# Four layer norms done by token halves, with a ring of four weight-piece slots, in a two-layer decoder step

## What was changed

The last output stripes ahead of a norm (four after out0 and out1; the last two rows, in four pieces, after down0 and down1) run first for tokens 0 to 271, then for tokens 272 to 543. The norm runs once for each token half, with its own means, variance and reciprocal. The next product's first four stripes run for the first half and then for the second, in all eight PSUM banks; the second half's mean matmuls stand within the first of these half stripes, the first half's within the first half stripe of tokens 272 to 543 ahead of the norm. The ring becomes four slots of a high buffer and a raw buffer, and the low part is written over the raw piece; a load into a slot waits until TensorE is done with it. All eight rows of a half are centred by GpSimd. The final output is stored by halves, in eight transfers. The diff, cut to its core:

```diff
--- before.py
+++ after.py
-GEMMS = [("in0", 28, 28), ("out0", 8, 8), ("up0", 44, 44), ("down0", 24, 8),
-         ("in1", 20, 20), ("out1", 8, 8), ("up1", 44, 44), ("down1", 24, 8)]
+GEMMS = [("in0", 28, 28), ("out0", 8, 4), ("up0", 44, 44), ("down0", 24, 6),
+         ("in1", 20, 20), ("out1", 8, 4), ("up1", 44, 44), ("down1", 24, 6)]
...
+FULL = (4, 6, 4, 6)
+TOK = (slice(0, HT), slice(HT, T))
...
-        split = span(R, RING_AT, 4 * 1024).rearrange("p (s h n) -> p s h n", s=2, h=2)
-        raw_at = RING_AT + 4 * 1024
-        raw = [span(F, raw_at + (3 - s) * 1024, 1024) for s in range(4)]
+        piece_at = [RING_AT + (3 - s) * 2048 for s in range(4)]
+        raw = [span(F, at + 1024, 1024) for at in piece_at]
+        split = [(span(R, at, 1024), span(R, at + 1024, 1024)) for at in piece_at]
...
-                    sp.wait_ge(w_lo, n - 3)
+                    sp.wait_ge(pieces, n - 3)
...
-            for m in range(0, KC, 2):
-                sp.wait_ge(ln_hi, 24 + m + 2)
-                sp.dma_start(A["o_x"][:, m:m + 2, :], big[:, m:m + 2, :]).then_inc(out_done, 16)
-            sp.wait_ge(out_done, 16 * (KC // 2))
+            for h in range(2):
+                for m in range(0, KC, 2):
+                    sp.wait_ge(ln_hi, rows_at(3, h, m + 1))
+                    sp.dma_start(A["o_x"][:, m:m + 2, TOK[h]], big[:, m:m + 2, TOK[h]]).then_inc(out_done, 16)
+            sp.wait_ge(out_done, 16 * KC)
...
+            def half_stripe(bank, slot, ks, rhs, h, start, stop, ready=None, between=None, order=None):
+                order = order or range(ks)
+                for n, k in enumerate(order):
+                    if between and n == 4:
+                        between()
+                    if ready:
+                        ready(k)
+                    for w_part, v_part in ((0, 0), (0, 1), (1, 0)):
+                        mm = pe.matmul(ps[:, bank, 0:HT], split[slot][w_part][:, k * 128:(k + 1) * 128], rhs(k)[v_part][:, TOK[h]],
+                                       start=start and n == 0 and w_part + v_part == 0,
+                                       stop=stop and n == ks - 1 and w_part == 1)
+                return mm
+            def halves_first(name, r, rhs):
+                for h in range(2):
+                    pe.wait_ge(half_added, halves_added(r, h, FULL[r] if h == 0 else KC - 1))
+                    for s in range(4):
+                        if h == 0:
+                            pe.wait_ge(w_lo, PB[name] + (s + 1))
+                            if s < 2:
+                                pe.wait_ge(freed[s], SB[name])
+                            if s == 1:
+                                pe.wait_ge(half_added, halves_added(r, 1, 5) if FULL[r] == 4 else halves_added(r, 0, 7))
+                        ready = (lambda k: pe.wait_ge(ln_x, rows_at(r, h, k))) if s == 0 else None
+                        between = (lambda: norm_sums(r, 1)) if h == 0 and s == 0 else None
+                        mm = half_stripe(2 * s + h, s, KC, rhs, h, True, True, ready, between)
+                        if h:
+                            mm.then_inc(pieces, 1)
+            def out_product(name, r, rhs, ready, order=None):
+                for s in range(4):
+                    pe.wait_ge(w_lo, PB[name] + (s + 1))
+                    pe.wait_ge(freed[s % 2], SB[name] + s // 2)
+                    stripe(s % 2, s, KC, rhs, True, True, ready if s == 0 else None, order).then_inc(pieces, 1)
+                    if s == 1:
+                        shift_sum(r)
+                for h in range(2):
+                    for s in range(4):
+                        if h == 0:
+                            pe.wait_ge(w_lo, PB[name] + (s + 5))
+                            pe.wait_ge(freed[s % 2], SB[name] + 2)
+                        else:
+                            pe.wait_ge(half_added, halves_added(r, 0, s + 4))
+                        between = (lambda: norm_sums(r, 0)) if h == 1 and s == 0 else None
+                        half_stripe((0, 2, 1, 3)[s], s, KC, rhs, h, True, True, None, between, order).then_inc((half_pe, pieces)[h], 1)
+            def down_product(name, r, rhs):
+                layer = int(name[-1])
+                for n in range(20):
+                    m, part = n // 3, n % 3
+                    pe.wait_ge(w_lo, PB[name] + (n + 1))
+                    pe.wait_ge(hid_lo, FC * layer + (8, 16, FC)[part])
+                    if part == 0:
+                        pe.wait_ge(freed[m % 2], SB[name] + m // 2)
+                    stripe(m % 2, n % 4, (8, 8, 6)[part], lambda k: rhs(part * 8 + k), part == 0, part == 2).then_inc(pieces, 1)
+                    if n == 5:
+                        shift_sum(r)
+                for h in range(2):
+                    for n in range(20, 24):
+                        m, part = n // 3, n % 3
+                        if h == 0:
+                            pe.wait_ge(w_lo, PB[name] + (n + 1))
+                            if part == 0:
+                                pe.wait_ge(freed[m % 2], SB[name] + m // 2)
+                        between = (lambda: norm_sums(r, 0)) if h == 1 and n == 20 else None
+                        mm = half_stripe(2 * (m % 2) + h, n % 4, (8, 8, 6)[part], lambda k: rhs(part * 8 + k), h,
+                                         part == 0, part == 2, None, between)
+                        if h:
+                            mm.then_inc(pieces, 1)
+                        elif part == 2:
+                            mm.then_inc(half_pe, 1)
...
+            def mean_of_half(bank, row, h, start, stop):
+                return pe.matmul(ps[:, bank + h, 0:HT], K["mean_d"], row[:, TOK[h]], start=start, stop=stop)
+            def norm_sums(r, h):
+                pe.wait_ge(ln_sum, sums_at(r, KC - 2, h))
+                mean_of_half(4, ln_row(r, 0), h, True, False)
+                pe.wait_ge(ln_sqs, sums_at(r, KC - 2, h))
+                mean_of_half(6, ln_row(r, 2), h, True, False)
+                pe.wait_ge(half_added, halves_added(r, h, KC - 1))
+                mean_of_half(4, y[:, KC - 1, :], h, False, True).then_inc(ln_mean, 1)
+                pe.wait_ge(ln_sq, squares_at(r, KC - 1, h))
+                mean_of_half(6, square_row(r, KC - 1), h, False, True).then_inc(ln_var, 1)
...
-                if not (isinstance(n, int) and (n < 2 or n in (PB["out1"], PB["out1"] + 1))):
-                    act.wait_ge(pieces, n - 1)
-                act.activation(split[:, s % 2, 0, 0:size], raw[s][:, 0:size], ACT.Copy).then_inc(w_hi, 1)
...
+                def moments(h):
+                    act.wait_ge(ln_mean, 2 * r + h + 1)
+                    act.activation(shift[:, TOK[h]], ps[:, 4 + h, 0:HT], ACT.Square).then_inc(ln_dd, 1)
+                    act.activation(delta[:, TOK[h]], ps[:, 4 + h, 0:HT], ACT.Copy).then_inc(ln_delta, 1)
+                def deviation(h):
+                    act.wait_ge(ln_v, 2 * r + h + 1)
+                    row = ln_row(r, 1)[:, TOK[h]]
+                    act.activation(row, row, ACT.Sqrt, bias=eps[:, 0:1]).then_inc(ln_std, 1)
+                def out_high(h, *rows):
+                    for m in rows:
+                        act.wait_ge(ln_nrm, rows_at(r, h, m))
+                        act.activation((xhs if r < 3 else big)[:, m, TOK[h]], y[:, m, TOK[h]], ACT.Identity,
+                                       bias=K["ln_b"][:, 8 * r + m:8 * r + m + 1]).then_inc(ln_hi, 1)
...
+                if full == 4:
+                    hi(*next_piece(name, 4))
+                    square(4, 0)
+                    hi(*next_piece(name, 5))
+                    square(5, 0)
+                    square(6, 0)
+                    square(7, 0)
+                else:
+                    hi(*next_piece(name, 18))
+                    hi(*next_piece(name, 19))
+                    hi(*next_piece(name, 20))
+                    square(6, 0)
+                    hi(*next_piece(name, 21))
+                    square(7, 0)
+                moments(0)
+                deviation(0)
+                square(full, 1)
+                out_high(0, 0)
+                if full == 4:
+                    square(5, 1)
+                out_high(0, 1)
+                next_high(0)
+                out_high(0, 2, 3)
+                if full == 4:
+                    square(6, 1)
+                out_high(0, 4, 5)
+                square(7, 1)
+                next_high(1)
+                out_high(0, 6)
+                next_high(2)
+                out_high(0, 7)
+                moments(1)
+                deviation(1)
+                next_high(3)
+                out_high(1, *range(KC))
...
+                def add(m, h):
+                    if h == 0:
+                        ve.wait_ge(half_pe, halves_pe(r, m))
+                        ve.wait_ge(ln_w, 12 * r + 2 * (m - 2) + 2)
+                    else:
+                        ve.wait_ge(pieces, PB[name] + (m + 1) * pp)
```

(129 more changed lines are left out.)

200 lines of the change are left out of this document (88 added, 112 removed).

## The computation

```python
# 2 layers, 544 tokens (512 of a prompt, 32 of samples), D = 1024, DFF = 2816, fp32
for layer in range(2):
    mix = even_mixer(x) if layer == 0 else nsa(x)      # w_in, mixer, w_out
    x = layer_norm(ALPHA * x + mix, ln_mix_g[layer], ln_mix_b[layer])
    a, gate = split(x @ w_up)                           # D -> 2*DFF
    f = (gelu(causal_dwconv(a)) * gate) @ w_down        # DFF -> D
    x = layer_norm(ALPHA * x + f, ln_ffn_g[layer], ln_ffn_b[layer])

def layer_norm(x, g, b):
    mu = mean(x); var = mean(square(x - mu))
    return (x - mu) * rsqrt(var + EPS) * g + b
```

## Baseline

| quantity | value |
|---|---|
| time, median of 3 runs | 1911.7 us (1910.41 to 1914.77) |
| span of the profiled execution | 1913.2 us |
| TensorE matmul busy | 1778.6 us (93%) |
| TensorE weight load busy | 1600.7 us (84%) |
| VectorE busy | 985.1 us (51%) |
| ScalarE busy | 689.6 us (36%) |
| GpSimd busy | 369.9 us (19%) |
| share of the chain that ended last: TensorE / VectorE / ScalarE | 83% / 9% / 3% |

### Profiler output for the unedited kernel

One profiled execution on the slowest core, in us unless ns is written; L12 is line 12 of the kernel. 1 busy time (PEld: TensorE's weight loads), 2 busy tenths in 40 slices (PEclk: granted clock), 3 DMA queues, 4 the chain that ended last, 5 costly groups with the idle time before them and its releaser, 6 DMA issues.

```text
span 1913.2 us, 34978 instructions
## 1 busy us (share of the span) xinstructions
PE 1778.6 (93%) x13058; PEld 1600.7 (84%) x13058; DVE 985.1 (51%) x1476; ACT 689.6 (36%) x1212; POOL 369.9 (19%) x580
## 2 busy tenths in 40 slices
PE   8999998999999997997888899898978999999996
PEld 8999787999999997996555666575668899999996
DVE  3355567444443435224888663645634644444434
ACT  3222123333332223223777644443433333333222
POOL 0006233000000221001000244445514000000121
PEclk9999788999999998997999899999999899999998
DMA  7211031222223222241000187868742222222231
GB/s 276 88 67 56 34 114 52 89 88 88 88 85 94 85 90 99 86 133 55 1 1 1 52 290 230 296 191 274 258 146 75 71 88 88 88 88 87 81 91 47
DMA packets 89324, 206.17 MB, mean 108 GB/s; under 512 B 13289, under 2 KB 50698, under 8 KB 88466
## 3 DMA queue, kind: packets, MB, share of 16 engines
q1 hardware_dynamic: 71426, 145.00, 23.1%
q0 software_dynamic: 16800, 54.76, 8.4%
q10 hardware_dynamic: 1008, 5.16, 0.7%
HBM read 188.10 MB, written 16.76 MB: 107 GB/s over the span
## 4 chain that ended last, share of the span: by engine, by line
PE 83%; DVE 9%; ACT 3%; issue 2%; DMA 1%; SPq 1%; DVEq 0%; ACTq 0%; POOL 0%; POOLq 0%
PE ps L1341 62%; PE ps L706 3%; PE ps L707 3%; PE ps L818 2%; PE ps L650 2%; PE ps L636 2%; PE ps L709 2%; PE ps L710 1%; DVE rest L1053 1%; DMA slots<-in_slc_v 1%; SPq L490 1%; DVE slots L1987 1%; DVE slots L1068 1%; PE ps L1386 1%; PE ps L626 1%
## 5 line engine op out<-in xcount | busy, mean ns | idle before, releaser
L1341 PE MATMUL ps<-x_parts,piece_parts 128*128 128x272 f32 x6528 | 846.6, 293 | 38.3 <-DVE x_parts L1991 30.1
L1341 PEld LDWEIGHTS ps<-x_parts,piece_parts 128*128 128x128 f32 x6528 | 838.5, 192 | 47.0 <-issue 29.0
L1757 DVE TENSOR_TENSOR piece_parts<-ring,piece_parts 128x1024 fp32r<-128x1024 f32 (+1 forms) x200 | 243.8, 1219 | 613.0 <-ACT piece_parts L1579 613.0
L1579 ACT ACTIVATE piece_parts<-ring 128x1024 fp32r<-128x1024 f32 (+1 forms) x200 | 208.6, 1043 | 591.2 <-PE ps L1341 572.9
L1341 PE MATMUL ps<-big_parts,piece_parts 128*128 128x272 f32 x2176 | 336.4, 291 | 6.4 <-DVE big_parts L1206 6.4
L1341 PEld LDWEIGHTS ps<-big_parts,piece_parts 128*128 128x128 f32 x2176 | 298.9, 191 | 8.5 <-issue 8.1
L1341 PE MATMUL ps<-hidden_parts,piece_parts 128*128 128x272 f32 x704 | 145.2, 288 | 0.0
L920 ACT ACTIVATE chunk_hi<-slots 128x512 fp32r<-128x512 f32 x128 | 78.8, 627 | 154.2 <-PE ps L709 154.1
L1092 DVE TENSOR_TENSOR slots_low<-slots,chunk_hi 128x512 fp32r<-128x512 f32 x128 | 86.3, 690 | 69.8 <-ACT chunk_hi L920 69.4
L2130 POOL COPY slots<-slots 128x2 f32 (+1 forms) x44 | 21.6, 490 | 463.1 <-ACT slots L1717 463.1
L1341 PEld LDWEIGHTS ps<-hidden_parts,piece_parts 128*128 128x128 f32 x704 | 110.6, 188 | 0.0
(11 more groups left out here) (313 smaller groups left out, 1978.6 us busy)
## 6 DMA issues: line engine op xcount, KB each, us to landing
ring<-in_w_up SPq DMA_DIRECT2D x88, 512.0 KB, 3.4
ring<-in_w_in SPq DMA_DIRECT2D x48, 512.0 KB, 3.4
ring<-in_w_down SPq DMA_DIRECT2D x32, 512.0 KB, 3.5
slots<-in_cmp_k SPq DMA_DIRECT2D x128, 128.0 KB, 4.4
slots<-in_cmp_v POOLq DMA_DIRECT2D x128, 128.0 KB, 2.6
slots<-in_slc_k SPq DMA_DIRECT2D x128, 128.0 KB, 3.1
slots<-in_slc_v POOLq DMA_DIRECT2D x96, 128.0 KB, 4.4
ring<-in_w_out SPq DMA_DIRECT2D x16, 512.0 KB, 3.4
```

Of the source, the lines that this page charges most:

```text
L1341: mm = pe.matmul(ps[:, 2 * psum_set + h, 0:HT], split[:, slot % 2, w_part, k * 128:(k + 1) * 128], rhs(k)[v_part][:, h * HT:(h + 1) * HT], ...
L1579: act.activation(split[:, s % 2, 0, 0:size], raw[s][:, 0:size], ACT.Copy).then_inc(w_hi, 1)
L1757: ve.tensor_tensor(split[:, s % 2, 1, 0:size], raw[s][:, 0:size], as_f32(split[:, s % 2, 0, 0:size]), ALU.subtract).then_inc(w_lo, 1)
```

## Measured

The edit saved 1.5% of the run time.

The changed kernel takes 1885.35 us (median of 4 runs, 1884.04 to 1885.79) against 1913.21 us for the kernel before in the same job: ratio 0.9845, 95% interval 0.9828 to 0.9861, about 28 us or 1.5% faster. The profiled execution has a span of 1884.2 us.

What follows compares the result with a forecast made beforehand. TensorE was taken to bound the kernel in the products and starve at the four norms; gains of about 9, 11, 9 and 6 us sum to about 35 us, giving 1878 us, range 1865 to 1895.

Steps and rivals of the forecast that it cites:

- cover: At the inner norms: 10 to 12 us of second-half stripes over the first half's norm, 12 us of next-product stripes over the second's.
- The gain at the norms: At the three inner norms about 9, 11 and 9 us, and 6 at the end, about 35 us together.
- The end: After the last matmul only half a norm follows, some 15 us instead of 21.8, a gain of 6.
- what TensorE still loses at a norm: At each inner norm 8 to 10 us left: later first-half rows, splitting of the next pieces, start of the next product's evictions.
- The loss before: TensorE's loss at the three inner norms: about 16.5, 19 and 17 us, plus some 2 us each at a lower clock.
- three quarters of a stripe done in the gap: In the first and third norm gaps TensorE gets about three quarters of a 6.01 us stripe done, in the second a whole one.
- GpSimd's centring: At the norms, eight half rows on GpSimd take about 5.2 us a half, since four rows took 5.20 us.
- worst case: Waits bind each half's norm, GpSimd's centring slows VectorE's rows, TensorE waits out two nearly full norms: about 1930 us; slower 0.04.
- The splitting of the next pieces between rows: On ScalarE and VectorE at the norms, not covered, loads waiting for second-half stripes; part of the 8 to 10 us left.
- the list of what is left: Uncovered at a norm: first half's later rows (about 1 us each), next pieces' splitting, start of next evictions; 8 to 10 us.
- the sum: Gains of about 9, 11 and 9 us at the inner norms and 6 at the end, about 35 us in all.

## Looking back

### Why the prediction was right, and which of its terms were off

The change is faster by 28 us of 1913 (ratio 0.9845, interval 0.9828 to 0.9861), 1885.35 us where 1878 was forecast with a range of 1865 to 1895.

- **The main cause is cover, as forecast.** The idea was that TensorE works on the second half's output stripes while the first half's norm runs, and on the next product's first half stripes while the second half's runs. With only the first half's four mean matmuls moved behind the stripes, the kernel took 1921.24 us (one run), against 1915.7 us for the kernel before on that chip. With only the second half's means and rows put ahead of the next product, it took 1914.59 us, 0.9998 of the kernel before. Either cover alone leaves nothing of the gain: taking one away costs 8 to 12 us at an inner norm, without the means that moved. With one cover a norm in halves costs more than a whole one (44.6 to 46.8 us, where whole norms with the same ring took 42.4 to 43.0), and only both together bring the three inner norms from 43 us to 34 to 35 us (each with the next product's four stripes, 24 us of matmuls). Part of this is clock: at the first norm the granted clock of TensorE was 0.80 before and 0.95 after, worth some 3 us.

- **The gain at the norms was put too high: 9, 11, 9 and 6 us, 35 in all; they gave 5.6, 7.0, 6.5 and 6.1, 25 in all.** The end was right, where only half a norm follows the last stripe. At the inner norms the step that was off is what TensorE still loses at a norm, put at 8 to 10 us: it is 12 to 14 us, made of 9.8, 9.9 and 11.4 us in the norm stages and 1.8 to 3.7 us in the stages ahead of them, where the first half's means now stand. The 9.8 us at the first norm are 4.7 us of idle time, most of it waits for weight pieces, 3.4 us of the second half's means, and some 1.7 us by which the stripes ran longer at the lower clock. The loss before was put at 18.5, 21 and 19 us with 2 us each for the clock; the stages of 43.1, 43.0 and 43.7 us less 24.0 of stripes are 19.1, 19.0 and 19.7, so it was too high for the second norm. (The first was counted with three quarters of a stripe done in the gap; the trace has 30 of its 48 matmuls.)

- **The term within it that was mis-sized is GpSimd's centring.** It was put at 5.2 us a half, which fits under the cover. At the first norm the first half's took 7.5 us and the second half's 8.54 us, and beside it VectorE's row operations took 1.0 us, against 0.49 us once it was over. With the centring cut to 16 of 272 columns (the rest left out) the kernel took 0.977 of the kernel before, 14 us less, and the inner norms 29.7 to 30.5 us; what TensorE loses at a norm is then 7.5 to 9.3 us, about the 8 to 10 that were forecast. That is the price of the centring and of its overlap together, with 1.8 to 2.5 us a norm of it through the clock; the run does not part them. With four of the eight centrings back on VectorE the time was 0.9862 of the kernel before (interval 0.9839 to 0.9884), no clear difference from the change, so it is not shown that the overlap costs more than centring these rows on VectorE would. The forecast had this slowing only in its worst case. The page "SBUF — State Buffer" of the Trainium skill, under "Who interferes with whom", states that a VectorE instruction with two SBUF inputs contends with a GpSimd instruction that reads SBUF, and that one with at most one, outside the modes that use both ports, does not. The trace agrees: the row operations have two inputs there and double, and the reciprocal, with one, takes 1.84 us beside the centring and 1.84 us in the run with the narrow centring.

- **The splitting of the next pieces between rows was on the list of what is left, but it does not set the time by itself.** TensorE waits 2.62 us at the first norm for the fourth piece. With that piece split early the wait went, and the kernel was slower than the change, 0.9896 of the kernel before against 0.9845. Next in line at the first norm is a chain that had ended 0.1 us before TensorE was through: last row, load of the convolution history, the first feed-forward row, split of the fifth piece, from 321.5 to 331.9 us. With the fourth piece split early it ended 1.6 us later, as the history took 4.6 us to arrive and not 2.7. So this wait of TensorE was nearly all slack.

- **One gain was not in the sum: 5.8 us ahead of the first norm.** The last two stripes of the first product went from 32.1 to 26.3 us. The ring of four split slots alone, on the kernel before, gave 26.1 us there, 0.997 of the time (interval 0.9955 to 0.9986), and left the norms at 42.4 to 43.0 us and the end at 21.8. With two slots ScalarE's split of a piece waited for TensorE, VectorE's split waited for ScalarE's, and the states of the mixer that TensorE needed stood behind it: TensorE's waits for them were 7.8 us before and 5.0 after, and a stripe behind the first of them took 6.27 us and not 8.66, at a granted clock of 1.00 and not 0.69. That this made up for 5.8 of the 10 us that the norms fell short by is luck; without it the time would be some 1891 us by this sum, still within the range.

### What to carry to other kernels

When a serial step is cut in two so that each part runs under the other's matmuls, price both covers and the cost of the cut: here the covers are worth 8 to 12 us each at an inner norm, and the net gain is 6 to 7. Before work is given to an engine that looks idle, look for rows of another engine that run beside it, and take their duration with and without the overlap from the trace. A wait that is taken away is worth only the distance to the next chain that ends there, 0.1 us here; follow that chain to the next steady stretch before counting it.

### What the runs showed that had not been expected

- VectorE's operations on 128 x 272 rows take 0.49 us alone and 1.0 us beside GpSimd's centring, and the centrings took 8.54 us for eight in the changed kernel, about 1.07 us each, where three beside an add from PSUM and the reciprocal took 2.23 us, 0.74 each.
- The load of the convolution history, issued by GpSimd, was used 2.6 to 2.8 us after its issue where the next weight piece's load began 1.0 us or more behind it (changed kernel, narrow centring), and 4.4 to 5.5 us after it where that began 0.2 us behind it (fourth piece split early, four centrings on VectorE). In the kernel before and with the ring alone, 0.6 us apart, it was 2.7 to 2.9 us. So where TensorE freed the slot earlier, the load that the next chain waits for came later. That the two loads compete is inferred from these pairs; no run changed their distance alone, and with the second half put ahead of the next product the history took 3.6 us at the third norm with no such load beside it.
- The granted clock of TensorE in the inner norms' stretches was 0.80 to 0.88 before, 0.95 after and 1.00 with the narrow centring. The idle time of a stretch does not give it by itself: with four centrings on VectorE it was 1.00 at the first norm with 7.8 of 35.7 us idle, and in the changed kernel 0.95 with 4.7 of 33.8. Idle time can also be paid for in the next stage: with the fourth piece split early, the 11.3 us behind the first norm's last wait ran at 0.85.
